# Dense routing products of a PEER layer: fp32 or float32r in two parts, and the shape of the key products

## What was changed

- Dense products in float32r. gT holds the gates rounded to float32r, and bank 5 the rest (gate - gT). A new DVE step hots_low(g) multiplies the one-hots of the first index by the rest, two instructions of 2 x 128 elements, into f_hi and f_lo (hot_lo, one buffer). ACT's gates_in then multiplies the one-hots by gT as before, and waits for hots_lo in place of hots. dense(g) makes two products a token, into the same columns.
- hots_low(g) waits until dense(g - 1) is done, as its buffer is single.
- All chunks of u go by reduce; reduce_pair, right_half and add_right go.
- The order: on ACT split(n + 4), h_step(n), gates_in(g + 1); on DVE hots_low(g + 1), hots(g + 2), mix(g), late(n); on PE reduce(n), dense(g). Ahead of the loop only gates_in(0).

```diff
-        xres = sb("xres", [P, KT, TOK])
+        with nc.sbuf_tensor("xres", [P, KT, TOK], F32) as xres:
+            pass
+        hots_at_xres = sb("hots", [P, KT * TOK], F32R)
...
-        hot = xres[:].rearrange("p a b -> p (a b)").rearrange("p (b c k s) -> p b c k s", b=2, c=2, k=4)
+        hot = hots_at_xres[:, :].rearrange("p (b c k s) -> p b c k s", b=2, c=2, k=4)
+        hot_lo = [x[:, :].rearrange("p (k s) -> p k s", k=2) for x in (f_hi, f_lo)]
...
-                if paired(n):
-                    act.wait_ge(S("u_added"), n - DENSE_AT + 1)
-                else:
-                    act.wait_ge(chunk_used, EXP_U + n + 1)
+                act.wait_ge(chunk_used, EXP_U + n + 1)
...
-            def right_half(n):
-
-                act.wait_ge(chunk_used, EXP_U + n + 1)
-                if n > DENSE_AT:
-                    act.wait_ge(S("u_added"), n - DENSE_AT)
-                act.activation(right, bank[n % RING][:, TOK:2 * TOK], ACT.Copy).then_inc(S("u_right"), 1)
-
             def gates_in(g):
-                act.wait_ge(S("hots"), g + 1)
+                act.wait_ge(S("hots_lo"), g + 1)
                 for k in range(4):
-                    m = act.activation(hot[:, g % 2, 0, k], hot[:, g % 2, 0, k], ACT.Copy, scale=gT[:, 4 * g + k:4 * g + k + 1])
+                    m = act.activation(hot[:, g % 2, 0, k], hot[:, g % 2, 0, k].bitcast(F32), ACT.Copy, scale=gT[:, 4 * g + k:4 * g + k + 1])
                 m.then_inc(S("hots_gated"), 1)
...
                     gates_in(0)
-                    gates_in(1)
...
-                if paired(n):
-                    right_half(n)
+                if DENSE_AT <= n < NKEY - 1:
                     split(EXP_U + n + AHEAD + 1)
                 h_step(n)
...
-                if 2 <= n - DENSE_AT + 2 < GROUPS:
-                    gates_in(n - DENSE_AT + 2)
+                if 1 <= n - DENSE_AT + 1 < GROUPS:
+                    gates_in(n - DENSE_AT + 1)
...
             dve.wait_ge(S("routing_turned"), 1)
-            dve.tensor_copy(gT[:, :], bank[5][:, 0:TOK]).then_inc(S("gate_made"), 1)
+            own.after(dve.tensor_copy(gT[:, :].bitcast(F32R), bank[5][:, 0:TOK]))
+            own.after(dve.tensor_tensor(bank[5][:, 0:TOK], bank[5][:, 0:TOK], gT[:, :], ALU.subtract))
+            dve.sem_inc(S("gate_made"), 1)
...
+            def hots_low(g):
+
+                dve.wait_ge(S("hots"), g + 1)
+                if g >= 1:
+                    dve.wait_ge(S("dense"), g)
+                for half in range(2):
+                    t = 4 * g + 2 * half
+                    low = bank[5][:, t:t + 2].rearrange("p (k s) -> p k s", s=1).broadcast_to([P, 2, 128])
+                    m = dve.tensor_tensor(hot_lo[half], hot[:, g % 2, 0, 2 * half:2 * half + 2].bitcast(F32), low, ALU.mult)
+                m.then_inc(S("hots_lo"), 1)
...
             hots(0)
+            hots_low(0)
             hots(1)
...
-            def add_right(n):
-
-                dve.wait_ge(S("u_right"), n - DENSE_AT + 1)
-                b = bank[n % RING]
-                dve.tensor_tensor(b[:, 0:TOK], b[:, 0:TOK], right, ALU.add).then_inc(S("u_added"), 1)
-
             for n in range(DENSE_AT, NKEY):
                 g = n - DENSE_AT
-                if paired(n):
-                    add_right(n)
+                if g + 1 < GROUPS:
+                    hots_low(g + 1)
                 if g + 2 < GROUPS:
                     hots(g + 2)
...
-            def reduce_pair(b, o):
-
-                s = b % RING
-                pe.wait_ge(lo_ready, b + 1)
-                for k in range(KT):
-                    c = slice(k * P, k * P + P)
-                    pe.matmul(o[:, :], w_hi[:, s, c], x_pair[:, k].rearrange("p a t -> p (a t)"), start=k == 0, stop=False, skip_group_check=True)
-                    m = pe.matmul(o[:, 0:TOK], w_lo[:, s, c], x_hi[:, k], start=False, stop=k == KT - 1, skip_group_check=True)
-                m.then_inc(chunk_used, 1)
...
                 for k in range(4):
-                    m = pe.matmul(bank[6 + g % 2][:, k * P:k * P + P], hot[:, g % 2, 0, k], hot[:, g % 2, 1, k], start=True, stop=True)
+                    o = bank[6 + g % 2][:, k * P:k * P + P]
+                    pe.matmul(o, hot[:, g % 2, 0, k], hot[:, g % 2, 1, k], start=True, stop=False)
+                    m = pe.matmul(o, hot_lo[k // 2][:, k % 2], hot[:, g % 2, 1, k], start=False, stop=True)
                 m.then_inc(S("dense"), 1)
...
-                if paired(n):
-                    reduce_pair(EXP_U + n, bank[n % RING])
-                else:
-                    reduce(EXP_U + n, bank[n % RING][:, 0:TOK])
+                reduce(EXP_U + n, bank[n % RING][:, 0:TOK])
```

## What the kernel has to compute

```
def chunk(xc):
    q = (xc @ w_q).reshape(tc, PEER_HEADS, 2, PEER_DQ // 2)
    s = jnp.einsum('thpd,hpkd->thpk', q, sub_keys)
    s_top, i_top = lax.top_k(s, PEER_TOPK)
    ...
    gate = jax.nn.softmax(best, axis=-1)
    ue = jnp.take(expert_u, expert, axis=0)
    ve = jnp.take(expert_v, expert, axis=0)
    h = jax.nn.gelu(jnp.einsum('thkd,td->thk', ue, xc), approximate=False)
    return jnp.einsum('thk,thkd->td', gate * h, ve)
```

## The kernel as it stood

| | us |
|---|---|
| median of 3 runs | 1479.94 (1477.16 to 1480.68) |
| the profiled execution | 1480.53 |
| its span | 1478.6 |
| PE busy | 1413.0 (96%) |
| DVE busy | 993.4 (67%) |
| ACT busy | 844.6 (57%) |
| POOL busy | 354.1 (24%) |

### One profiled run, no edit

One profiled execution on the slowest core, in us unless ns is written; L12 is line 12 of the kernel. 1 busy time (PEld: TensorE's weight loads), 2 busy tenths in 40 slices (PEclk: granted clock), 3 DMA queues, 4 the chain that ended last, 5 costly groups with the idle time before them and its releaser, 6 DMA issues.

```text
span 1478.6 us, 30218 instructions
## 1 busy us (share of the span) xinstructions
PE 1413.0 (96%) x11138; PEld 1300.3 (88%) x11138; DVE 993.4 (67%) x1844; ACT 844.6 (57%) x1615; POOL 354.1 (24%) x179
## 2 busy tenths in 40 slices
PE   5999899999989988889999999999999999999997
PEld 4989889999969988889999999999988888888885
DVE  5487657878766667569974967777765555555554
ACT  5345546655646683545444568888875545454453
POOL 0040000000000192057884036666661000000000
PEclk9999999999989999999999999999999999999998
DMA  6547656767834300455656554444446666666661
GB/s 242 177 157 251 205 200 201 242 232 254 271 98 147 112 4 4 131 183 157 186 184 187 175 168 143 143 143 143 143 143 218 193 196 190 196 190 193 195 190 56
DMA packets 68369, 252.93 MB, mean 171 GB/s; under 512 B 7585, under 2 KB 7841, under 8 KB 67489
## 3 DMA queue, kind: packets, MB, share of 16 engines
q1 hardware_dynamic: 67104, 245.40, 51.9%
q10 hardware_dynamic: 1152, 5.98, 1.1%
HBM read 249.25 MB, written 2.10 MB: 170 GB/s over the span
## 4 chain that ended last, share of the span: by engine, by line
PE 88%; DVE 5%; ACT 3%; issue 2%; POOL 1%; DMA 0%; ACTq 0%; DVEq 0%; POOLq 0%
PE bank L2150 24%; PE bank L1608 14%; PE bank L1609 13%; PE bank L1610 13%; PE bank L1627 8%; PE bank L1628 4%; PE bank L2113 4%; PE bank L1966 1%; ACT w_hi L505 1%; DVE w_lo L942 1%; POOL arena L1585 1%; DVE arena L963 1%; PE bank L2098 0%; DVE arena L960 0%; PE bank L1661 0%
## 5 line engine op out<-in xcount | busy, mean ns | idle before, releaser
L505 ACT ACTIVATE w_hi<-raw 128x1024 fp32r<-128x1024 f32 x416 | 438.3, 1054 | 183.4 <-PE bank L2150 167.6
L942 DVE TENSOR_TENSOR w_lo<-raw,w_hi 128x1024 fp32r<-128x1024 f32 x297 | 364.2, 1227 | 227.5 <-ACT w_hi L505 224.8
L1608 PE MATMUL bank<-x_pair,w_hi 128*128 128x256 f32 x1584 | 464.1, 293 | 16.4 <-DVE x_pair L970 5.5
L1609 PE MATMUL bank<-x_pair,w_hi 128*128 128x256 f32 x1584 | 453.8, 286 | 0.0
L1610 PE MATMUL bank<-x_pair,w_lo 128*128 128x256 f32 x1584 | 453.5, 286 | 0.0
L1560 POOL TENSOR_TENSOR w_lo<-raw,w_hi 128x1024 fp32r<-128x1024 f32 x119 | 286.3, 2406 | 263.6 <-ACT w_hi L505 189.6
L1608 PEld LDWEIGHTS bank<-x_pair,w_hi 128*128 128x128 f32 x1584 | 308.9, 195 | 26.7 <-issue 20.5
L1609 PEld LDWEIGHTS bank<-x_pair,w_hi 128*128 128x128 f32 x1584 | 310.1, 196 | 0.4
L1610 PEld LDWEIGHTS bank<-x_pair,w_lo 128*128 128x128 f32 x1584 | 309.6, 195 | 0.0
L2150 PE MATMUL bank<-w_hi,x_pair 128*128 128x512 f32 x1016 | 271.7, 389 | 0.0
L2150 PEld LDWEIGHTS bank<-w_hi,x_pair 128*128 128x128 f32 x1016 | 190.7, 188 | 39.5
(11 more groups left out here) (320 smaller groups left out, 1693.3 us busy)
## 6 DMA issues: line engine op xcount, KB each, us to landing
raw<-in_u SPq DMA_DIRECT2D x128, 512.0 KB, 3.5
raw<-in_v SPq DMA_DIRECT2D x128, 512.0 KB, 4.3
raw<-in_w_in SPq DMA_DIRECT2D x54, 512.0 KB, 4.4
arena<-in_ada SPq DMA_DIRECT2D x48, 512.0 KB, 5.0
raw<-in_w_up SPq DMA_DIRECT2D x44, 512.0 KB, 5.0
raw<-in_w_down SPq DMA_DIRECT2D x22, 512.0 KB, 3.9
raw<-in_w_out SPq DMA_DIRECT2D x16, 512.0 KB, 4.2
raw<-in_w_q SPq DMA_DIRECT2D x16, 512.0 KB, 3.5
```

The costliest lines, as they stand in the source:

```text
L505: act.activation(w_hi[:, s], raw[:, s], ACT.Copy).then_inc(hi_ready, 1)
L942: dve.tensor_tensor(w_lo[:, s], raw[:, s], w_hi[:, s].bitcast(F32), ALU.subtract).then_inc(lo_ready, 1)
L1608: pe.matmul(o, w, xh, start=start, stop=False, skip_group_check=True)
L1609: pe.matmul(o, w, xl, start=False, stop=False, skip_group_check=True)
```

## Measured

The edit hardly moved the run time (+0.35%).

The changed kernel takes 1484.07 us, the median of 6 runs (1482.57 to 1486.02), against 1479.13 for 6 runs of the kernel before (1477.16 to 1480.68). The ratio is 1.0035 [1.0022, 1.0048]: slower by about 5 us, a third of a per cent, just beyond what a measurement of this kernel can tell from no change. The forecast was 1487.5 with a range of 1481 to 1500.

What follows compares the result with a forecast made beforehand. PE was taken to bound the kernel, its dense products by weight loads. Dense stage +7.9, last chunks +0.15 and stage end -0.3 gave +7.75 us on the median 1479.94: 1487.5 us, range 1481 to 1500.

Steps and rivals of the forecast that it cites:

- What binds the dense product: Dense products on PE: each takes as long as loading 128 x 128 four-byte weights, one every 0.111 to 0.113 us.
- the pitch of a 128-column float32r product: Dense products on PE: 0.116 us between products, ends 0.112 and 0.120; step 3.81, +7.9 us over 64 steps.
- The chunks: Chunks on PE: 24 products of 256 columns take 2.88 us; +0.15 us for the three chunks without dense products.
- ACT and DVE at no cost: Dense stage: the added DVE multiplications, 0.87 us together, and ACT's gatings never make PE wait; costed at nothing.
- the cover: Dense stage: PE's 2.88 us of chunk products hide the DVE and ACT work for the next group, 0.5 us to spare.
- The wait behind DVE: Rival, gates_in(g+1) behind hots_low(g+1): beyond 1.37 us for both multiplications, each 0.1 costs 6.4 us; worst about 1562; chance 0.07.
- The end of the stage: After the last group: PE's 1.30 us wait for f_lo shrinks as POOL's low part starts earlier, -0.3 us.
- Float32r weights that come in fast: Rival, dense products: columns set the pace at 0.066 us each, step 3.41, -17.5 us, about 1462; chance 0.13.
- Counted in passes: Dense products by fp32's four passes: they would halve to about 0.45 us a step, estimated 1457; the prediction rejected it.

Runs made afterwards that it cites:

- the first experiment: Changed kernel with only its chunk part undone (chunks 60 to 126 by reduce_pair again, dense products still float32r): 1478.34 us, ratio 0.9997 to the kernel before.
- The second experiment: Kernel before with only the chunks changed (all by reduce, dense products still fp32): 1484.27 us, ratio 1.0035 to the kernel before.
- two added multiplications: Changed kernel with two more DVE multiplications of 256 elements ahead of each hots_low, into a spare tile: 1498.88 us, ratio 1.0142 to the kernel before.
- the bf16 kernel: Changed kernel with one-hots and both parts of the gate in bf16: 1459.21 us, ratio 0.9868 to the kernel before; run again, 1459.05 us, 0.9859.
- The half-columns kernel: Changed kernel with each dense product streaming only 64 of its 128 moving columns, loads unchanged: 1484.54 us, ratio 1.0039 to the kernel before.
- the bf16 kernel with pairs: Changed kernel with one-hots and gate parts in bf16, and chunks 60 to 126 by reduce_pair again: 1455.59 us, ratio 0.9831 to the kernel before.

## Review

### Why the prediction was right

**What binds the dense product.** Right. Equal recorded loads in both types, and a pitch of 0.111 with a single moving column, were taken to mean that weights set the pace. The changed kernel's dense loads are the row that was asked for: eight a step, 192 ns each.

```profile
L2097 PEld LDWEIGHTS bank<-hots x256: 192/192/192, 864.4 to 1102.8; 128*128 128x128 f32 x128
```

Halving weights and halving columns shows it directly, and the first experiment shows that the type alone changes nothing.

**The term that was mis-sized** is the pitch of a 128-column float32r product. Its bounds were 0.112 and 0.120, and I took the middle, 0.116, as "neither is nearer". It measured 0.111, a hair below the low end, which was the row that shared the load. The row with the same limit was nearer than the row with the same type. This made the step 3.773 instead of 3.81 (0.005 x 8 = 0.04; ends 3.78 and 3.84), and with 64 steps 2.4 us of the forecast's surplus of 3.4; another 0.8 is the median before, 1479.13 of six runs in place of the 1479.94 of three. So 1484.07 lies below the ends that the sum gave, near 1485.5 and 1490, and the range held it by the slack that it had below them. The sum from rows of after is 5.7 + 0.15 - 0.2 = 5.6, and the medians differ by 4.9.

**The chunks.** Right: 24 products take 2.88. What the text left open was how the loss divides. Its parts, read by themselves, would have given the chunk 2.88 - 2.83 = 0.05 a step and the dense group the rest. The second experiment gives the chunk 0.083: inside the stage a chunk of reduce_pair costs 3.684 - 8 x 0.111 = 2.80 on the mean, as two of three go at pairs of 0.347; the two chunks that I read the earlier trace rows were at 0.354. Since the forecast set the whole new step against the whole old one, this did not enter its sum, beyond the three last chunks.

**ACT and DVE at no cost.** Right, and the cover was about right: 0.5 estimated, 0.47 in the rows and 0.44 by two added multiplications. Two multiplications were costed at 0.87 by their recorded length of 0.433; their starts lie 0.33 apart, so the pair takes 0.67 of DVE's time and 0.75 from the first start to the last end (1001.44 to 1002.19), and twice the row's length overstates both. The view of groups, 866 to 1112, beside the earlier trace rows (busy us, mean ns, idle before), then the second multiplication by source line (ns min/median/max):

```profile
L1458 DVE TENSOR_TENSOR f_hi<-hots,bank 128x256 fp32r<-128x256 f32 x63 | 26.5, 421 | 47.7 <-PE bank L2098 47.7
L854 ACT ACTIVATE hots<-hots,i0T 128x128 fp32r<-128x128 f32 x252 | 80.9, 392 | 14.1 <-DVE f_lo L1458 14.1
...
L1458 DVE TENSOR_TENSOR f_lo<-hots,bank x64: 411/414/420, 858.7 to 1099.9; 128x256 fp32r<-128x256 f32 x64
```

DVE stands 0.75 a step for the dense group and ACT 0.22 for DVE, and neither reaches PE. The wait behind DVE was a real place, as the two added multiplications show, but its price was never paid: with one operand in a bank, the second multiplication took 411 to 420 ns throughout, although a low part on POOL overlaps it in 63 of the 64 groups.

**The end of the stage.** Right: the wait for f_lo shortened from 1.30 to 1.08.

```profile
1113.70 2.10 DVE L1499 TENSOR_TENSOR f_lo<-arena,f_hi 128x256 fp32r<-128x256 f32 x1
...
1115.85 0.73 PE L2132 MATMUL bank<-w_hi,f_hi 128*128 128x512 f32 x2 [1.08 <-DVE f_lo L1499]
```

**The rivals.** Float32r weights that come in fast: refuted, 192 ns; it needed two-byte weights, and with those its time, 1462, was close to the 1459 that the bf16 kernel took. Counted in passes the dense group should have halved; the first experiment measures no difference. The Trainium skill, TensorE: Matmul & The Clock Gate, section LDWEIGHTS, puts a load at its columns divided by 1.2, 107 ns for 128 and 53 for 64. The four-byte rows, one every 111 ns at 128 columns and every 60 at 64, agree with it nearly; the bf16 rows, 128 columns every 57 ns, do not. They fit the fast weight load for types other than FP32 that the prediction names, with float32r counted as FP32.

### What to carry to other kernels

Before a product is split into cheaper ones, look at whether its pace is set by its columns or by its weights: a row with weights of the same shape and type and next to no columns tells it, and if the pitch stays, cheaper arithmetic buys nothing while narrower weights do. Of a change with two halves, time each alone: here one half was free and the other the whole loss, and narrower weights with the old chunks make a version that is 1.7% faster than the kernel before, at the price of a gate in fewer bits. Work hidden on a second engine is to be counted from starts and from the busy table, not from recorded lengths or from the span less recorded waits.

### What the runs showed that was not expected

Weights of two bytes are recorded at half the load time of weights of four (98 against 192 ns), as the theory behind the bf16 kernel supposed, and their products follow every 0.057 us against 0.111, whereas float32r counts as four bytes in every row here. The load of 64 columns is recorded at 134 ns, not half of 192, though its pitch of 0.060 is about half.

A product's recorded length says little about its cost: 128 and 64 columns of float32r both show medians of 273 to 277 ns and a pitch of 0.11. The half-columns kernel's line, by source:

```profile
L2097 PE MATMUL bank<-hots x256: 196/276/277, 866.4 to 1104.3; 128*128 128x64 f32 x128
```

And the pairs of 512 and 256 columns run at a mean of 0.347 in some chunks and 0.353 in others, in a fixed turn, at a granted clock of 1.00: of three steps one is longer in the kernel before (3.67, 3.67, 3.71), of two one in the first experiment and in the bf16 kernel with pairs (3.29, 3.34). Chunks of 24 products show no such turn. What sets it was not tried.
